# One large clear instead of six, a later one-hot row pick, and an addition moved from GpSimd to VectorE, in a two-layer diffusion trunk step

## The chip, the cores and the metric

The kernel runs on one core of one Trainium2 chip. The metric is device time in microseconds (us), median of the runs, lower is better. PE is TensorE (PEld its weight loads), DVE is VectorE, ACT is ScalarE, POOL is GpSimd, SP is SyncE. SPq, ACTq and POOLq are the DMA issues of an engine.

## The reference

A stream of 384 tokens (128 context, 256 latent) of width 1024 passes through two layers. What matters of each layer:

```python
h  = rms_norm(x) * (1 + scale1) + shift1
z  = h @ w_in                                # 1024 x 7680, nine blocks of 512 columns first
...                                          # gating, attention, DFT branches, merged @ w_out
h2 = rms_norm(x) * (1 + scale2) + shift2
y = zeros
for e in range(16):                          # each token goes to 2 of 16 experts
    a = silu(h2 @ w_g[e]) * (h2 @ w_u[e])
    y = y + gates[:, e:e+1] * (a @ w_d[e])
x = x + gate2 * y
```

shift, scale and gate come from a modulation product with w_mod, of which this kernel computes 512-column pieces between other work.

## The kernel before

Every engine has a program of its own, written out by hand, and all order between them comes from semaphores. Layers are numbered l = 0 and 1; I call them the first and the second.

**Weights.** A float32 weight is split into a high part (ACT copy to fp32r) and a low part (weight minus high part), and each product is three matmuls. Weights travel in pairs: one pair is 512 KB of weights in one of six raw buffers (RAW = 6). SP issues the load of a pair when the buffer's former pair has its low part made. In the dense part of a layer, ACT makes the high part (L1327) and POOL the low part (L1945, 2.4 us each), in a ring of three (RING). In the expert part, ACT makes the high part (L1822) and DVE the low part (`expert_lo`, L2438), in a ring of six (RING_MOE). Pairs are counted from 0 in each part; I write pair 6 for the seventh.

**SP's order at the start of a layer's dense part** (L506 to L532). Pairs 0 to 5 are loaded; then come `const_loads` (first layer only) or a wait for the former layer's end (second layer), and `small_loads`: four rows of q and k norms, then lamv, rope0, anorm, ws (all 128 partitions), then three DFT tables (L488), then pair 6 and so on. On the way, after pairs 20, 22, ... 30, SP issues six DMAs (L525) that each write 512 KB of zeros to `part_rows`, a table of 768 x 1024 in HBM.

**ACT beside it** (L1547 to L1560). In order: high parts up to pair 5, evacuation of the first block, high part of pair 6, a copy for modulation block 6, then the issue of two 1 MB loads `own<-w_mod` for modulation block 7 (`own_load`, L1350), then high parts of pairs 7, 8, 9. PE uses those two loads right after pair 6 (`mod_part`, L631, in `beside_dense`), both halves, before it goes on with pair 7.

**Experts.** The tokens of an expert are picked by a one-hot matrix `pick` that DVE compares (`make_pick`, three instructions, L2444), PE multiplies with token numbers (`token_sums`, L1151), DVE copies out (`slot_rows`), and POOL uses for a gather. `make_pick(e + 3)` belongs to expert e. PE asks for the token sums of expert e + 3 after two of the eight up pairs that it works through in `expert(e)`. For expert 3, `make_pick(3, 3)` stands in the DVE program ahead of the low parts 5 to 8 of the head. Results of the first 14 experts are written by POOL with indirect DMAs to `part_rows`, two rows for each token, which is why it must be zero. POOL waits for the zeros at L1974.

**The end of a layer.** After the last scatter, POOL issues six loads of 512 KB: for each of three token tiles t, first rows to `y`, second rows to `y_second` (L1986). POOL then adds y_second to y (L1989), and DVE, which has finished its expert work with `turned_pick` (L2455), waits for `parts_added`, multiplies by the gate (L2557) and adds to x (L2558). After those six instructions DVE reads a flag (`second_pass`), makes the low part of the last expert's output (L2619), and only then can PE do the last combining matmuls (L1312).

Of the kernel before, what the change touches and what calls it, by code (L numbers as in the profile page):

```python
# [21 lines left out]
ALU = mybir.AluOpType  # L22
AX = mybir.AxisListType

P = 128
DEPTH = 2
D = 1024
NT = 3
T = NT * P
# [7 lines left out]
NE = 16  # L37
# [82 lines left out]
DENSE0, DENSE_CHUNK0 = [p for p, _ in _DENSE], [c for _, c in _DENSE]  # L120
# [32 lines left out]
def bank_of(u):  # L153
# [17 lines left out]
R_NORM2 = R_MERGED + KD  # L171
AUX_ROUNDS = R_NORM2
ROW = D + 2 * NE
CLEAR_AT = 20
LOOSE = NE - 2
NO_TOKEN = 2 * T

# [16 lines left out]
    yb_hi=HEADS, yb_ready=HEADS, merged_done=6, mT_hi=KD, mT_ready=KD, x_mid=NT,  # L194
    logit_acc=1, logit_copied=1, score_done=1, mask_done=1, slot_acc=1, slot_done=1, flag_ready=1,
    h2_copied=NT, h2_out=16 * (NT + 1), gate_ready=1,
    pick_ready=NE, idx_acc=NE, idx_ready=NE, pickT_ready=2, scattered0=16 * LOOSE // 2, scattered1=16 * LOOSE // 2, zeroed=16 * 6, parts_in=16 * 2, parts_added=NT, X_acc=NE + 1, xe_hi=NE + 1, xe_ready=NE + 1,
    gathered0=16 * NE // 2, gathered1=16 * NE // 2, silu_done=NE,
    a_done=NE, eT_acc=NE, eT_hi=NE, eT_ready=NE, out_hi=NE + 1, out_ready=3,
    comb_acc=COMBINED, comb_done=COMBINED, x_ready=NT,  # L200
# [17 lines left out]
def build(nc, io):  # L218
    sems = {}

    def sem(name):
        if name not in sems:
            sems[name] = nc.alloc_semaphore(name)
        return sems[name]

    def at(name, l, k):

        return l * PER[name] + CREDIT.get(name, 0) + k
# [79 lines left out]
    y = place("y", [P, NT, D], F32, r_vv)  # L308
# [61 lines left out]
    part_rows = nc.dram_tensor("part_rows", (2 * T, D), F32).ap()  # L370
# [8 lines left out]
    class Chain:  # L379
# [5 lines left out]
        def link(self, ins):  # L385
            self.n += 1
            ins.then_inc(self.sem, 1)
            self.eng.wait_ge(self.sem, self.n)
# [27 lines left out]
    def is_expert(e, n):  # L416

        return isinstance(e, int) and e == n
# [37 lines left out]
    def sync_program(sp):  # L456
# [18 lines left out]
        def small_loads(l):  # L475

            rows = [(lamv[:, :, :], io["lambda_qk"][bass.ds(l, 1), :, :].broadcast_to([P, 4, DQ])),
                    (rope0[:, :, :, :], io["t_rope"]),
                    (anorm[:, :], io["a_norm_w"][bass.ds(l, 1), :].broadcast_to([P, W])),
                    (ws[:, :, :], io["a_w_s"][bass.ds(l, 1), :, :, :].rearrange("a g p q -> p (a g) q"))]  # L480
            for i, name in enumerate(("q_norm_w", "k_norm_w")):
                for m in range(MAPS):
                    sp.dma_start(qkn[:, i, m, :], io[name][bass.ds(l, 1), :].broadcast_to([P, DQ])
                                 ).then_inc(sem("qkn_in"), 16)
            for dst, src in rows:
                sp.dma_start(dst, src).then_inc(sem("small_in"), 16)
            for dst, src in ((dft_lat, io["t_dft_lat"]), (dft_pr, io["t_dft_pr"]), (dft_ch, io["t_dft_ch"])):
                sp.dma_start(dst[tuple([slice(None)] * len(dst.shape))], src).then_inc(sem("dft_in"), 16)  # L488

# [16 lines left out]
        for l in range(DEPTH):  # L506
            p = DENSE0[l]
            for kind, which, half, pairs in USES:
                for k in range(pairs):
                    c = PAIR_CHUNK[p]  # L510
                    if p < FIRST_PAIRS:
                        p += 1
                        continue
                    if kind == "in":
                        load(c, w_in, l * D + 2 * P * k, which * W)
                    elif kind == "gate":
                        load(c, w_in, l * D + 2 * P * k, IN_COLS - 3 * D + which * D + half * W)
                    elif kind == "br":
                        load(c, w_br[which], l * pairs * 2 * P + 2 * P * k, half * W)
                    else:  # L520
                        load(c, w_out, l * D + 2 * P * k, half * W)
                    p += 1
                    i, odd = divmod(p - DENSE0[l] - CLEAR_AT, 2)
                    if 0 <= i < 6 and odd == 0:
                        sp.dma_start(part_rows[i * P:(i + 1) * P, :], io["t_zeros"].broadcast_to([P, D])).then_inc(sem("zeroed"), 16)  # L525
                    if p == DENSE0[l] + RAW:
                        if l == 0:
                            for dst, src in const_loads():
                                sp.dma_start(dst, src).then_inc(sem("const_in"), 16)  # L529
                        else:  # L530
                            sp.wait_ge(sem("x_ready"), at("x_ready", l, 0))
                        small_loads(l)  # L532
            for b in beside_router(l):
                for part in range(2):
                    if not in_own_buffer(*b, part):
                        load_mod(*b, part)

            def load_up(e, i, q):

                place = expert_chunk(l, 0, q)[0]  # L540
                src = (w_eg, w_eu)[i // 4]
                sp.dma_start(raw[:, place, :, :],
                             src[bass.ds((l * NE + e) * D + i % 4 * 2 * P, 2 * P), :].rearrange("(p k) n -> p k n", k=2)
                             ).then_inc(landed[place], 16)

            def load_down(e, i, q):

                place = expert_chunk(l, 0, q)[0]
                if is_expert(e, NE - 1):
                    src = w_ed[bass.ds((l * NE + e) * W + i % 2 * 2 * P, 2 * P), i // 2 * W:(i // 2 + 1) * W].rearrange("(k p) n -> p k n", p=P)  # L550
                else:
                    src = w_ed[bass.ds((l * NE + e) * W + i * P, P), :].rearrange("p (k n) -> p k n", k=2)
                sp.dma_start(raw[:, place, :, :], src).then_inc(landed[place], 16)

            for i in range(HEAD):
                if i < RAW:
                    for name, value in released(MOE_CHUNK0[l] + i - RAW).items():
                        sp.wait_ge(sem(name), value)
                else:
                    split(l, 0, i - RAW)  # L560
                load_up(0, i, i)

            def expert(e, k):
                last = is_expert(e, NE - 1)
                for j in range(4 if last else PAIRS_EXPERT):
                    split(l, e, HEAD + j - RAW)
                    if last or j >= 8:
                        load_down(e, j % 4 if last else j - 8, HEAD + j)
                    else:
                        load_up(e + 1, j, HEAD + j)  # L570

            expert_loop(sp, expert)

            def turn(e, b):
                for i in range(6):
                    sp.wait_ge(sem(f"over_dve{l}"), over_at("dve", e, b, OVER_DVE["pick"] if i == 0 else OVER_DVE[f"c{i - 1}"]))
                    src = (w_eg, w_eg, w_eu, w_eu, w_ed, w_ed)[i]
                    row = (l * NE + e) * (D if i < 4 else W) + (i % 2 * W if i < 4 else 0)
                    col = 0 if i < 4 else (i % 2) * W
                    sp.dma_start(raw[:, 0:2, :, :].rearrange("p c k n -> p (c k) n"), src[bass.ds(row, 4 * P), col:col + W].rearrange("(k p) n -> p k n", p=P)  # L580
                                 ).then_inc(sem(f"over_dma{l}"), 16)

            second_pass(sp, l, turn)
# [1356 lines left out]
    def gpsimd_program(pool):  # L1940
# [10 lines left out]
        for l in range(DEPTH):  # L1951
# [19 lines left out]
                                        bounds_check=last_part, oob_is_err=False).then_inc(sem(name), 16)  # L1971

            last_part = pool.to_reg(2 * T - 1)
            pool.wait_ge(sem("zeroed"), at("zeroed", l, 16 * 6))  # L1974
            for e in range(3):
                fetch_rows(e, e)
            for e in range(LOOSE):
# [5 lines left out]
            for t in range(NT):  # L1983
                both = part_rows[2 * P * t:2 * P * (t + 1), :].rearrange("(p s) n -> p s n", s=2)
                for s, dst in enumerate((y[:, t, :], y_second[t][:, :])):
                    pool.dma_start(dst, both[:, s, :]).then_inc(sem(f"parts_in{t}"), 16)  # L1986
            for t in range(NT):
                pool.wait_ge(sem(f"parts_in{t}"), at("parts_in", l, 32))
                pool.tensor_tensor(y[:, t, :], y[:, t, :], y_second[t][:, :], ALU.add).then_inc(sem("parts_added"), 1)  # L1989


    def vector_program(dve):
# [40 lines left out]
        for l in range(DEPTH):  # L2033
# [407 lines left out]
            def make_pick(e, k):  # L2441

                for t in range(NT):
                    ins = dve.tensor_scalar(pick[:, k % 2, t, :], iota[:, 0:P], slot[:, t, bass.ds(e, 1)], None, ALU.is_equal)  # L2444
                ins.then_inc(sem("pick_ready"), 1)
# [48 lines left out]
            def expert(e, k):  # L2494
# [5 lines left out]
                    turned_pick(e, k)  # L2500
                    return

                if more_picks and not is_expert(e, 0):
                    make_pick(e + 3, k + 3)
                expert_lo(e, 14)
                act_lo(e)
# [37 lines left out]
            expert_lo(0, 3)  # L2544
            expert_lo(0, 4)
            slot_rows(2, 2, ps[:, 0, 0:2])
            make_pick(3, 3)
            for q in range(5, 9):
                expert_lo(0, q)
            rows_lo(1, 1, at("xe_hi", l, 3))  # L2550
# [2 lines left out]
                expert_lo(0, q)  # L2553
            expert_loop(dve, expert)
            for t in range(NT):
                dve.wait_ge(sem("parts_added"), at("parts_added", l, t + 1))
                link(dve.tensor_tensor(y[:, t, :], y[:, t, :], gbc[:, 1, min(t, 1), :], ALU.mult))  # L2557
                link(dve.tensor_tensor(x[:, t, :], x[:, t, :], y[:, t, :], ALU.add))  # L2558

# [170 lines left out]
```

## Time and profile before

| | |
|---|---|
| runs | 1676.59, 1677.47, 1672.98 us; median 1676.59 |
| profiled execution | 1676.59 us; its span 1674.8 us, so 1.8 us lie around the span |
| busy share of the span | PE 95%, PEld 75%, DVE 64%, ACT 55%, POOL 31% |
| mean granted TensorE clock | 0.979 of full |
| HBM read and written | 378.52 MB and 27.89 MB |

The span is the time from the first to the last instruction. The granted clock is given as a share of 2.4 GHz; 0.50 is the 1.2 GHz level. Times in rows count from the start of the span.

### The profile page before, as it was taken

Reading aid. Unit: us, or ns where it says so; the run is one execution under the profiler, and the core shown is the slowest. Engines: PE = TensorE matmul, PEld = TensorE weight load, DVE = VectorE, ACT = ScalarE, POOL = GpSimd, SP = SyncE. Lnnn points to the kernel's source line nnn. Section 1 sums busy time; section 2 is a strip of 40 time slices with the busy share of each in tenths; the row PEclk is TensorE's granted clock in tenths of the full one; section 3 lists DMA queues with packets and bytes.
Section 4 is the critical chain, followed back from the end, with each engine's and each line's share of the span. In section 5 each row is a group of like instructions: output and inputs, shape, how many; then the busy total and the mean of one; then the engine's idle time right before and its main releaser. Section 6 shows DMA issues by size and latency. Waiting matters only on the chain.

```text
span 1674.8 us, 21627 instructions
## 1 busy us (share of the span) xinstructions
PE 1583.9 (95%) x7771; PEld 1248.7 (75%) x7771; DVE 1070.0 (64%) x1519; ACT 926.0 (55%) x1284; POOL 515.1 (31%) x253
## 2 busy tenths in 40 slices
PE   7899999989998999999879999999999999999996
PEld 5577777877774788888767777777777677888884
DVE  2216546673344899999862257377433579999998
ACT  3343445434334788888735343444352567888882
POOL 2334554443520111111134445544444111111112
PEclk9899999999998999999989999999999999999998
DMA  9754442344358999999947543432443479999994
GB/s 362 260 189 145 132 126 89 101 132 138 113 178 303 341 352 367 359 364 364 356 158 249 185 154 102 138 90 86 145 148 114 162 259 366 359 369 365 362 352 184
DMA packets 153311, 381.70 MB, mean 228 GB/s; under 512 B 20612, under 2 KB 26374, under 8 KB 153212
## 3 DMA queue, kind: packets, MB, share of 16 engines
q1 hardware_dynamic: 122704, 325.32, 56.0%
q10 hardware_dynamic: 20140, 36.56, 6.2%
q0 software_dynamic: 10368, 18.51, 3.0%
q8 instruction: 60, 0.98, 0.2%
q14 instruction: 39, 0.32, 0.1%
HBM read 378.52 MB, written 27.89 MB: 243 GB/s over the span
## 4 chain that ended last, share of the span: by engine, by line
PE 75%; DVE 9%; DMA 7%; ACT 4%; issue 2%; SPq 2%; POOL 1%; ACTq 0%; DVEq 0%; POOLq 0%
PE ps L598 61%; PE ps L607 4%; DVE wxl L2438 2%; PE ps L631 2%; PE ps L944 2%; DMA raw<-w_e_down 2%; PE ps L972 1%; DMA own<-w_mod 1%; PE ps L878 1%; DMA raw<-w_e_up 1%; DVE uv L2213 1%; DMA y_second<-part_rows 1%; ACT wh L1327 1%; SPq L529 1%; PE ps L650 1%
## 5 line engine op out<-in xcount | busy, mean ns | idle before, releaser
L1945 POOL TENSOR_TENSOR wl<-raw,wh 128x1024 fp32r<-128x1024 f32 x168 | 410.0, 2443 | 539.0 <-ACT wh L1327 538.7
L2438 DVE TENSOR_TENSOR wxl<-raw,wxh 128x1024 fp32r<-128x1024 f32 x384 | 461.9, 1221 | 48.0 <-ACT wxh L1822 36.9
L1822 ACT ACTIVATE wxh<-raw 128x1024 fp32r<-128x1024 f32 x384 | 405.0, 1059 | 107.1 <-PE ps L598 70.3
L598 PE MATMUL ps<-wxh,xeT 128*128 128x512 f32 x1024 | 351.1, 405 | 4.1 <-issue 2.9
L1327 ACT ACTIVATE wh<-raw 128x1024 fp32r<-128x1024 f32 x168 | 176.6, 1055 | 241.0 <-PE ps L598 237.4
L598 PE MATMUL ps<-wh,hTh 128*128 128x512 f32 x720 | 294.1, 408 | 6.6 <-DVE hTl L2060 4.7
L598 PE MATMUL ps<-wh,hTl 128*128 128x512 f32 x720 | 282.5, 392 | 0.0
L598 PE MATMUL ps<-wl,hTh 128*128 128x512 f32 x720 | 282.2, 392 | 0.0
L598 PEld LDWEIGHTS ps<-wxh,xeT 128*128 128x128 f32 x1024 | 195.9, 191 | 45.9 <-issue 4.3
L598 PE MATMUL ps<-wxl,xeT 128*128 128x512 f32 x512 | 202.2, 395 | 0.0
L598 PEld LDWEIGHTS ps<-wh,hTh 128*128 128x128 f32 x720 | 136.4, 189 | 40.7 <-issue 7.9
L598 PEld LDWEIGHTS ps<-wh,hTl 128*128 128x128 f32 x720 | 136.1, 189 | 29.7
L598 PEld LDWEIGHTS ps<-wl,hTh 128*128 128x128 f32 x720 | 136.5, 190 | 27.7 <-issue 0.5
L598 PE MATMUL ps<-wxh,eaT 128*128 128x512 f32 x480 | 153.2, 389 | 0.0
L1959 POOL DMA_INDIRECT xg<-h_rows,slot_index x32 | 51.2, 1600 | 208.5 <-DVE slot_token L2451 167.1
L598 PEld LDWEIGHTS ps<-wxl,xeT 128*128 128x128 f32 x512 | 98.0, 191 | 18.1 <-issue 0.5
L598 PEld LDWEIGHTS ps<-wxh,eaT 128*128 128x128 f32 x480 | 90.1, 188 | 18.6
L598 PE MATMUL ps<-wxl,eaT 128*128 128x512 f32 x240 | 93.4, 389 | 0.0
L1968 POOL DMA_INDIRECT part_rows<-oe_row_odd,slot_dest x14 | 14.7, 1048 | 191.5 <-ACT oe_row_odd L1849 191.5
L1968 POOL DMA_INDIRECT part_rows<-oe_row_even,slot_dest x14 | 14.8, 1054 | 172.7 <-ACT oe_row_even L1849 172.7
L598 PE MATMUL ps<-wh,mT 128*128 128x512 f32 x192 | 61.5, 398 | 0.0
L598 PE MATMUL ps<-wh,ybT 128*128 128x512 f32 x192 | 61.0, 393 | 0.0
(264 smaller groups left out, 2169.2 us busy)
## 6 DMA issues: line engine op xcount, KB each, us to landing
raw<-w_e_gate SPq DMA_DIRECT2D x128, 512.0 KB, 5.9
raw<-w_e_up SPq DMA_DIRECT2D x128, 512.0 KB, 5.4
raw<-w_e_down SPq DMA_DIRECT2D x128, 512.0 KB, 5.5
raw<-w_in SPq DMA_DIRECT2D x120, 512.0 KB, 3.8
own<-w_mod ACTq DMA_DIRECT2D x27, 1024.0 KB, 8.7
raw<-w_mod SPq DMA_DIRECT2D x36, 512.0 KB, 5.0
raw<-w_br_b SPq DMA_DIRECT2D x16, 512.0 KB, 3.8
raw<-w_out SPq DMA_DIRECT2D x16, 512.0 KB, 3.8
```

The lines of the kernel that those rows point to most:

```text
L529: sp.dma_start(dst, src).then_inc(sem("const_in"), 16)
L598: ins = pe.matmul(out, act_hl[i], w_hl[j], start=start and n == 0, stop=stop and n == 2)
L607: return pe.transpose(out, in_, ident[0:n, 0:n])
L631: last = pe.matmul(ps[32 * j:32 * j + 32, bank, :], cs[:, 4 * half + j, :], w[:, j, :], start=half == 0, stop=half == 1 and not (n in GATE ...
L650: pe.matmul(ps[:, bank, :], selb[:, g, :], modrow[:, slot, :], start=True, stop=True).then_inc(sem("gate_acc"), 1)
L944: last = pe.matmul(out, qT[rows, t * P:(t + 1) * P], keys, start=True, stop=True)
L1327: act.activation(wh[:, p % RING, :, :], raw[:, c % RAW, :, :], ACT.Copy).then_inc(sem("hi_done"), 1)
L1822: act.activation(wxh[:, q % RING_MOE, :, :], raw[:, place, :, :], ACT.Copy).then_inc(sem("hi_done"), 1)
L1945: pool.tensor_tensor(wl[:, p % RING, :, :], raw[:, PAIR_CHUNK[p] % RAW, :, :], wh[:, p % RING, :, :].bitcast(F32), ALU.subtract).then_inc( ...
L1959: pool.indirect_dma_start(xg[:, k % 2, :], None, h2_rows[:, :], bass.IndirectOffsetOnAxis(ap=slot_index[:, k % 4:k % 4 + 1], axis=0), boun ...
L1968: pool.indirect_dma_start(part_rows[:, :], bass.IndirectOffsetOnAxis(ap=slot_dest[:, k % 4:k % 4 + 1], axis=0), oe_rows[k % 2][:, :], None ...
L2438: dve.tensor_tensor(wxl[:, q % RING_MOE, :, :], raw[:, expert_chunk(l, 0, q)[0], :, :], wxh[:, q % RING_MOE, :, :].bitcast(F32), ALU.subtr ...
```

## The change

Three edits. The six clears of 512 KB after pairs 20 to 30 become one clear of 3 MB (all 768 rows) in `small_loads`, between ws and the DFT tables; the semaphore counts follow. `make_pick(3, 3)` leaves the head and is done at the start of DVE's `expert(0)`, as for all other experts, behind the low parts 9 to 13 and ahead of low part 14. The addition of y_second to y leaves POOL; DVE waits for the loads itself and does it as the first of three instructions for each tile.

```diff
+            sp.dma_start(part_rows[:, :], io["t_zeros"].broadcast_to([2 * T, D])).then_inc(sem("zeroed"), 16)
             for dst, src in ((dft_lat, io["t_dft_lat"]), (dft_pr, io["t_dft_pr"]), (dft_ch, io["t_dft_ch"])):
...
-                    i, odd = divmod(p - DENSE0[l] - CLEAR_AT, 2)
-                    if 0 <= i < 6 and odd == 0:
-                        sp.dma_start(part_rows[i * P:(i + 1) * P, :], io["t_zeros"].broadcast_to([P, D])).then_inc(sem("zeroed"), 16)
...
-            pool.wait_ge(sem("zeroed"), at("zeroed", l, 16 * 6))
+            pool.wait_ge(sem("zeroed"), at("zeroed", l, 16))
...
-            for t in range(NT):
-                pool.wait_ge(sem(f"parts_in{t}"), at("parts_in", l, 32))
-                pool.tensor_tensor(y[:, t, :], y[:, t, :], y_second[t][:, :], ALU.add).then_inc(sem("parts_added"), 1)
...
-                if more_picks and not is_expert(e, 0):
+                if more_picks:
                     make_pick(e + 3, k + 3)
...
             slot_rows(2, 2, ps[:, 0, 0:2])
-            make_pick(3, 3)
             for q in range(5, 9):
                 expert_lo(0, q)
...
             for t in range(NT):
-                dve.wait_ge(sem("parts_added"), at("parts_added", l, t + 1))
+                dve.wait_ge(sem(f"parts_in{t}"), at("parts_in", l, 32))
+                link(dve.tensor_tensor(y[:, t, :], y[:, t, :], y_second[t][:, :], ALU.add))
                 link(dve.tensor_tensor(y[:, t, :], y[:, t, :], gbc[:, 1, min(t, 1), :], ALU.mult))
                 link(dve.tensor_tensor(x[:, t, :], x[:, t, :], y[:, t, :], ALU.add))
```

## Rows read from the trace of the kernel before

**Rows 1.** Windows: length, busy PE PEld DVE ACT POOL, PEclk, DMA share, GB/s.

```profile
79.00:500.00 421.00, 408.35 (x1980) 319.84 (x1980) 205.48 (x303) 178.66 (x312) 180.75 (x74) 0.99 0.43 134
584.00:832.00 248.00, 247.36 (x1174) 204.41 (x1172) 233.96 (x284) 204.31 (x214) 35.91 (x30) 1.00 0.97 359
```

**Rows 2.** Source line L525, the clears: durations in ns, and times to landing.

```profile
L525 SPq DMA_DIRECT2D part_rows<-t_zeros x12: 497/502/665, 105.6 to 988.8; - x12
...
DMA to landing us min/median/max: 4.5/5.2/8.0
```

**Rows 3.** Timeline of SP, first layer: start, duration, what.

```profile
44.83 2.45 SPq L488 DMA_DIRECT2D dft_lat<-t_dft_lat  x1
...
51.06 22.80 SPq L467 DMA_DIRECT2D raw<-w_in  x10
```

**Rows 4.** Windows of the first layer's start.

```profile
45.00:50.00 5.00, 3.73 (x17) 2.86 (x18) 3.79 (x4) 2.00 (x5) 2.39 (x1) 1.00 0.12 38
50.00:55.00 5.00, 5.00 (x23) 3.93 (x22) 1.02 (x2) 1.82 (x3) 2.39 (x1) 1.00 0.83 272
...
60.00:65.00 5.00, 5.00 (x24) 4.14 (x23) 0.00 (x0) 2.50 (x3) 3.10 (x2) 1.00 1.05 386
```

**Rows 5.** The chain that ended last, 0 to 125 us: start, length, what.

```profile
51.06 9.68 DMA raw<-w_in
...
61.19 14.40 DMA own<-w_mod
...
75.63 1.94 PE ps L631 x8
```

**Rows 6.** Timelines of SP, ACT and PE, second layer's start.

```profile
872.04 58.73 SPq L467 DMA_DIRECT2D raw<-w_in  x14
...
891.58 1.07 ACT L1327 ACTIVATE wh<-raw 128x1024 fp32r<-128x1024 f32 x1
892.02 1.99 ACTq L1350 DMA_DIRECT2D own<-w_mod  x2
...
904.38 1.92 PE L631 MATMUL ps<-own,cs 128*32 128x512 f32 x16
```

**Rows 7.** Timelines of DVE and PE, and a window, where the experts begin.

```profile
553.08 6.89 DVE L2438 TENSOR_TENSOR wxl<-raw,wxh 128x1024 fp32r<-128x1024 f32 x6
...
555.96 0.39 PE L1151 MATMUL ps<-tokens_r,pick 128*128 128x2 f32 x3
...
575.85 0.67 DVE L2444 TENSOR_SCALAR pick<-iota,slot 128x128 fp32r<-128x128 f32 x3
...
576.58 0.80 PE L1151 MATMUL ps<-tokens_r,pick 128*128 128x2 f32 x3 [2.05 <-DVE pick L2444]
...
580.00:585.00 5.00, 5.00 (x16) 3.93 (x15) 2.33 (x2) 3.03 (x4) 0.81 (x1) 0.66 0.99 394
...
1366.88 6.89 DVE L2438 TENSOR_TENSOR wxl<-raw,wxh 128x1024 fp32r<-128x1024 f32 x6
...
1369.75 0.39 PE L1151 MATMUL ps<-tokens_r,pick 128*128 128x2 f32 x3
...
1390.90 0.49 PE L1151 MATMUL ps<-tokens_r,pick 128*128 128x2 f32 x3 [2.56 <-DVE pick L2444]
```

**Rows 8.** Timelines of DVE and POOL at the ends of both layers.

```profile
836.04 0.74 DVE L2455 TENSOR_SCALAR pickT<-iota,slot_token 128x384 fp32r<-128x384 f32 x1
...
838.22 3.21 POOL L1989 TENSOR_TENSOR y<-y,y_second 128x1024 f32<-128x1024 f32 x1 [1.66 <-DMA y_second<-part_rows]
...
842.79 3.27 DVE L2558 TENSOR_TENSOR x<-x,y 128x1024 f32<-128x1024 f32 x1
...
847.35 1.23 DVE L2558 TENSOR_TENSOR x<-x,y 128x1024 f32<-128x1024 f32 x1
...
1646.84 0.62 DVE L2455 TENSOR_SCALAR pickT<-iota,slot_token 128x384 fp32r<-128x384 f32 x1
...
1657.80 1.23 DVE L2558 TENSOR_TENSOR x<-x,y 128x1024 f32<-128x1024 f32 x1
```

More of the change, by code:

```diff
@@ L173 @@
 ROW = D + 2 * NE
-CLEAR_AT = 20
 LOOSE = NE - 2
@@ L196 @@
     h2_copied=NT, h2_out=16 * (NT + 1), gate_ready=1,
-    pick_ready=NE, idx_acc=NE, idx_ready=NE, pickT_ready=2, scattered0=16 * LOOSE // 2, scattered1=16 * LOOSE // 2, zeroed=16 * 6, parts_in=16 * 2, parts_added=NT, X_acc=NE + 1, xe_hi=NE + 1, xe_ready=NE + 1,
+    pick_ready=NE, idx_acc=NE, idx_ready=NE, pickT_ready=2, scattered0=16 * LOOSE // 2, scattered1=16 * LOOSE // 2, zeroed=16, parts_in=16 * 2, X_acc=NE + 1, xe_hi=NE + 1, xe_ready=NE + 1,
     gathered0=16 * NE // 2, gathered1=16 * NE // 2, silu_done=NE,
```

## The prediction, made before the changed kernel was run

> **What bounds the kernel now.** I read the windows by stage first. In the dense part PE is busy for 408 of 421 us while the DMA engines are busy 0.43 of the time; in the expert part PE is busy for 247.4 of 248 us, with DMA at 0.97 and DVE at 234 [rows 1]. So the kernel is bound by TensorE, and the change can only move the time where PE is idle or where it becomes idle. I then read the chain of waits around each of the three edits, the timelines of SP, ACT, DVE and PE there, and the windows for the granted clock and the DMA rate. Three places matter: the start of each layer, where SP's queue is full; the first expert of each layer; and the end of each layer, where PE waits for DVE.
>
> The measurement tells a change from none from about 0.3% on, here 5.0 us.
>
> **The clear, six into one and earlier.** What goes: six issues of 0.50 us in each layer, which land in 4.5 to 8.0 us [rows 2]. They stand where DMA is busy 0.43 of the time and SP waits for buffers anyway [rows 1]. The cover is this idle DMA time; the gain is 0 (were it gone, six times 1.36 us, the time of 0.524 MB at 386 GB/s, would come up, but no wait of the chain there is a DMA).
>
> What comes: 768 rows of 4 KB, 3.15 MB, into SP's queue ahead of the three DFT tables and pairs 6, 7, 8 and on. The DFT tables are used after pair 13, so they have time; the pairs are the question.
>
> First layer. SP issues the first DFT table at 44.83 and pair 6 at 51.06 [rows 3]. Pair 6 lands 9.68 us later, at 60.74, ACT is waiting for it, and behind it in ACT's order stands the issue of the two modulation loads, at 61.19 at the latest. These land 14.40 us later, and at 75.63 PE starts on the second of them [rows 5]. From 55 on DMA is full, 386 GB/s [rows 4]. So pair 6 is on the path through ACT: late is first pair 6, then its high part, then the modulation load, then PE. The whole clear at 386 GB/s takes 3.15 / 0.386 = 8.2 us. Some of it fills a hole: in 50 to 55 DMA moved 272 GB/s where 386 fit, 0.57 MB or 1.5 us [rows 4]. Cost 8.2 - 1.5 = **6.7 us**. The load on the queue behind pair 6 is the same as before, only later, so I let the modulation load keep its 14.4 us. Low end: the hole in 45 to 50 (38 GB/s) is filled too, another 1.74 MB or 4.5 us, leaving 2.2. High end: nothing is filled, 8.2, and PE, idle for longer, then runs longer at the 1.2 GHz level; the one fall whose clock the rows show cost 3.4 us (below, [rows 7]), and I allow 3 more, 11.2 in all.
>
> Second layer. Pair 6 is issued at 872.04, and ACT makes its high part only at 891.58, without waiting for DMA; the modulation loads are issued at 892.02 and used at 904.38 [rows 6]. That is 19.5 us for a pair that needed 9.7 when the queue was full [rows 5]; 8.2 more make 17.9. Cost **0**, with 1.6 us to spare. The modulation loads have 12.4 us, and 14.4 were needed in the full queue of the first layer, but the queue is by then some 3 us further; bounds 0 to 2.
>
> On this the Trainium skill ("DMA: Bandwidth & Descriptors", Bandwidth) says to batch DMAs to 1 MiB or more for 75% or more of peak, with 425 GB/s measured for 16 MB. By it the merged clear would take an estimated 3.15 / 0.425 = 7.4 us instead of 8.2, and the sum would be 0.8 us lower. Here loads of 512 KB already run at 386 GB/s when queued back to back, so I use the row.
>
> **The later pick.** The three compares cost the same wherever they stand; what changes is who waits. PE reaches the token sums of expert 3 at 555.96 in the first layer and 1369.75 in the second, without a wait. The low parts 9 to 14 are one row of six in 6.89 us, from 553.08 and from 1366.88 [rows 7]. In the new order the pick comes behind the fifth of them: 553.08 + 5 x 1.15 + 0.67 (the three compares of a pick) = 559.5, and 1366.88 + 5 x 1.15 + 0.67 = 1373.3 [rows 7]. PE stands 3.5 us in each layer, and with it pairs 10 to 13 and, behind those, ACT, whose ring they free. What it took from the head (0.6 us ahead of low parts 5 to 8) gains 0, because DVE waits for ACT shortly afterwards.
>
> But this wait displaces another. Now PE waits 2.05 us before 576.58, and 2.56 us before 1390.90, for the pick of expert 4 [rows 7]. It would arrive there at 574.5 + 3.5 = 578.0 and at 1388.3 + 3.5 = 1391.9, and that pick, late by 0.6 to 1 us, should be there. So PE is later by 578.0 - 576.6 = 1.4 and by 1391.9 - 1390.9 = 1.0: **2.4 us**. The clock: after the old wait it was 0.66 of full from 580 to 585 [rows 7], and as low in the 5 us before, 3.4 us lost in 10; in the second layer, where I have no such row, I take half of that, 1.7. I assume that the new wait costs the same and the old goes with its wait. Bounds: no fall after the new waits, 2.4 - 5.1 = -2.7; a fall as long as the first layer's in both, 2.4 + 1.7 = 4.1.
>
> **The addition on DVE.** Now the six instructions of DVE run from the end of pickT (836.78) to 848.58, with a 3.27 us addition beside a POOL addition that is otherwise 1.23 [rows 8]. After: nine instructions at 1.25 us (1.23 and a step to the next [rows 8]) are 11.25 us. They start where pickT ends, at 836.78 and 1647.46, and end at 848.03 and 1658.71, against 848.58 and 1659.03 [rows 8]. The loads are there: the second tile's landed at 838.22, and DVE wants it at 840.5. Gain 0.55 + 0.32 = **-0.9 us**. Bounds: 0 if a load is late; -1.5 if pickT, which takes 0.74 and 0.62 beside POOL, loses 0.3 in each layer too. It hides behind nothing: PE waits for what stands behind it.
>
> The Trainium skill ("SBUF — State Buffer", SBUF: two separate sides) calls the port pair that DVE and GpSimd share an exclusive lock, where the loser fully blocks. The addition of 3.27 us beside POOL's agrees: 2.04 us more than the 1.23 of the one alone. By it, with two such blocked additions in a layer, leaving POOL out returns an estimated 2 x 2.04 = 4.1 us and DVE takes over 3 x 1.25 = 3.75, a gain of 0.3 in a layer; the sum would be 0.3 us higher.
>
> **Sum.** 6.7 + 0 + 2.4 - 0.9 = +8.2 us. The profiled execution is 1676.59, with 1.8 us around its span, and equals the median: 1676.6 + 8.2 = **1684.8 us**, slower by 0.49%.
>
> **Rivals.**
> - *The clear is hidden* (not slower). From 45 to 50 DMA moves 38 GB/s, 0.12 busy, though much is issued [rows 4]. If the clear's packets fill it, pair 6 is late by 2.2 us or less, and the sum is 2.2 + 2.4 - 0.9 = +3.7 or less: 1678 to 1680.3. It decides at 3.5 us of delay, below which the sum stays under 5.0. Against: whatever keeps the queue slow there stands ahead of the clear, and SP is held 2.45 us at the next issue [rows 3].
> - *The second layer pays too.* If its queue drains like the first, with 14.4 us for the modulation loads behind a backlog, or a full queue's wait on pair 6, 2 to 7 us more: 1687 to 1692. For: only 1.6 us of margin. Against: three pairs, not six, stand behind the clear, since buffers are not free.
> - *The pick pays back.* PE's new wait is not followed by a low clock, while the old one's low clock goes: 6.7 - 2.7 - 0.9 = +3.1, 1679.7, no change to be told. Against: waits of 2.05 and 2.56 us were both followed by one.
> - *The clears mattered where they stood*, and their leaving gives something back: against it is that no DMA stands on the chain there; at most a few us, 1680.
>
> **How the numbers follow.** Forecast (1681.6 to 1688.5) 0.60; clear hidden 0.16; second layer pays 0.11; pick pays back 0.10; clears mattered 0.03. Slower by over 0.3%: 0.60 + 0.11 + a part 0.04 of the others = 0.75. Within: 0.21. Faster: 0.04, for causes that I don't see. The range takes in the rivals to 1678.5 below, and 1690 above; left out are the lower part of the hidden clear and the upper end of the second layer.
>
> **What would show it.** In the chain, pair 6 of the first layer landing at 66 to 69 and PE's modulation product near 82 instead of 75.63; no DMA wait near 891 to 905; a PE wait on pick of 3.5 us at the third expert's token sums and none at the fourth's, in both layers; DVE's nine instructions at the end back to back, 1.25 us each. I am wrong if pair 6 lands before 64, if the clear runs on fewer DMA engines than the six did, or if the old wait for pick stays behind the new one.

## The result and the profile after

The changed kernel takes 1704.78 us (median of 4 runs, 1697.9 to 1706.21) beside 1677.03 of the kernel before. The ratio is 1.0161, 95% interval 1.0129 to 1.0194: 21 to 32 us slower. I had forecast 8.2 us slower, with a range that ended at 1690. The direction was right, the size wrong by a factor of three.

The profiled execution took 1699.66 us (span 1697.9), 23.1 us more than that of before. To see where they arise I compared the starts of the same matmuls, in order, in both traces. The product is late by 10.3 us at 85.95 in the first layer. When the first weight matmul of the second layer starts (877.62, before 870.93) 6.7 remain; behind that layer's product it is 18.2, and it ends at 23.2. So there are two losses, of 10 and of 11.5 us, both where a layer starts. The rest comes and goes in small steps; the table further down has it by stages.

The dense part and the expert part, shifted by 10 us, are as before [rows 1]. Windows of the changed kernel; length, busy PE PEld DVE ACT POOL, PEclk, DMA share, GB/s:

```profile
89.00:510.00 421.00, 408.54 (x1982) 320.02 (x1981) 205.30 (x302) 178.47 (x312) 180.77 (x74) 0.99 0.39 126
594.00:842.00 248.00, 246.53 (x1169) 203.61 (x1168) 234.86 (x286) 205.46 (x216) 36.17 (x31) 1.00 0.98 365
```

**First layer's start.** The chain that ended last; start, length, what. It has the same links as [rows 5]:

```profile
53.61 17.25 DMA raw<-w_in
70.88 0.39 ACT wh L1324
...
71.30 14.60 DMA own<-w_mod
...
85.95 1.94 PE ps L628 x8
```

Pair 6 is issued 2.55 us later than before and takes 17.25 us instead of 9.68. The modulation load keeps its length, 14.60 instead of 14.40, only later. What matters is the rate of the queue while the clear is in it. Windows of the changed kernel in both layers:

```profile
55.00:60.00 5.00, 5.00 (x30) 2.73 (x29) 2.61 (x14) 1.86 (x5) 0.29 (x1) 1.00 1.11 280
60.00:65.00 5.00, 5.00 (x24) 4.13 (x23) 0.00 (x0) 0.00 (x0) 0.00 (x0) 1.00 0.94 220
...
890.00:895.00 5.00, 4.86 (x23) 3.73 (x22) 3.26 (x8) 2.80 (x5) 2.90 (x2) 1.00 0.98 193
```

In the two slow windows the DMA engines are nearly as busy as in [rows 4], 0.98 and 0.94 against 1.05, but move 193 and 220 GB/s instead of 386. Packet by packet the trace has the 4 KB packets at a mean of 0.16 to 0.19 us in the first 4 us, then at 0.22 to 0.42 us for some 10 us, in both layers. The source line of the clear:

```profile
L486 SPq DMA_DIRECT2D part_rows<-t_zeros x2: 2205/2540/2876, 45.2 to 872.3; - x2
...
DMA to landing us min/median/max: 22.3/25.7/29.2
```

**Second layer's start.** Here I had forecast no cost. Timelines of SP, ACT and PE; the bracket is the idle time ahead and what ended it:

```profile
872.29 2.88 SPq L486 DMA_DIRECT2D part_rows<-t_zeros  x1
875.21 7.68 SPq L488 DMA_DIRECT2D dft_lat<-t_dft_lat  x1
...
884.42 32.35 SPq L466 DMA_DIRECT2D raw<-w_in  x10
```

```profile
904.85 1.06 ACT L1324 ACTIVATE wh<-raw 128x1024 fp32r<-128x1024 f32 x1 [6.50 <-DMA raw<-w_in]
904.86 0.94 ACTq L1347 DMA_DIRECT2D own<-w_mod  x2
```

```profile
914.62 1.07 PE L628 MATMUL ps<-own,cs 128*32 128x512 f32 x8 [1.83 <-DMA own<-w_mod]
919.72 1.94 PE L628 MATMUL ps<-own,cs 128*32 128x512 f32 x8 [4.03 <-DMA own<-w_mod]
```

SP is held 7.68 us at the issue behind the clear. Pair 6 is issued at 884.42, which is 12.4 us later than in [rows 6], with PE late by only 6.7. It takes 20.4 us. ACT waits 6.50 us for it, issues the modulation loads just then, and PE waits 1.83 and 4.03 us for these. The clock then stands at or near its 1.2 GHz level for two windows (0.55 and 0.50). The first line is the kernel before behind the same product, at full clock; the other two are the changed kernel:

```profile
905.00:910.00 5.00, 5.00 (x36) 3.39 (x25) 0.00 (x0) 2.87 (x5) 2.36 (x1) 1.00 0.64 175
917.00:922.00 5.00, 2.28 (x10) 0.62 (x11) 0.00 (x0) 0.28 (x1) 0.00 (x0) 0.55 0.41 144
922.00:927.00 5.00, 5.00 (x16) 4.23 (x17) 0.00 (x0) 1.98 (x4) 0.00 (x0) 0.50 0.46 142
```

**The pick.** Timeline of PE, token sums of experts 3 and 4 in each layer, the counterpart of [rows 7]:

```profile
568.93 0.49 PE L1148 MATMUL ps<-tokens_r,pick 128*128 128x2 f32 x3 [3.36 <-DVE pick L2438]
588.82 0.49 PE L1148 MATMUL ps<-tokens_r,pick 128*128 128x2 f32 x3
...
1392.15 0.80 PE L1148 MATMUL ps<-tokens_r,pick 128*128 128x2 f32 x3 [3.46 <-DVE pick L2438]
1413.57 0.49 PE L1148 MATMUL ps<-tokens_r,pick 128*128 128x2 f32 x3
```

New waits of 3.36 and 3.46 us, and no wait where 2.05 and 2.56 stood. The clock behind the wait in the second layer, in the kernel before (first line), in the changed kernel (second) and in experiment 4 below, which has the same later pick (third):

```profile
1392.00:1396.00 4.00, 4.00 (x12) 3.10 (x12) 3.30 (x6) 1.55 (x3) 1.03 (x1) 0.57 0.99 369
1392.00:1399.00 7.00, 6.85 (x18) 5.56 (x19) 4.32 (x7) 2.30 (x3) 0.99 (x1) 0.51 1.01 396
1378.00:1388.00 10.00, 9.87 (x48) 8.35 (x49) 9.37 (x14) 6.60 (x7) 0.99 (x1) 1.00 0.98 385
```

**The end of a layer.** Timeline of DVE, first layer, the first and the last of nine instructions (compare [rows 8]):

```profile
844.03 0.41 DVE L2449 TENSOR_SCALAR pickT<-iota,slot_token 128x384 fp32r<-128x384 f32 x1
844.36 1.22 DVE L2550 TENSOR_TENSOR y<-y,y_second 128x1024 f32<-128x1024 f32 x1
...
854.43 1.23 DVE L2552 TENSOR_TENSOR x<-x,y 128x1024 f32<-128x1024 f32 x1
```

They run back to back from 844.36 to 855.66, 11.3 us; the six of before took 11.8 us from the end of pickT. pickT itself takes 0.41 instead of 0.74.

### The profile page after: what moved, and what is told of

Same layout as the page of the kernel before. It is cut to its first block, busy times and chain, and to the rows that moved or that the text cites. A ratio compares the mean times of both kernels' runs of the same rounds, so it can differ in the third digit from the quotient of the medians.

```text
span 1697.9 us, 21617 instructions
## 1 busy us (share of the span) xinstructions
PE 1590.2 (94%) x7771; PEld 1251.0 (74%) x7771; DVE 1070.0 (63%) x1525; ACT 926.4 (55%) x1284; POOL 496.1 (29%) x247
## 4 chain that ended last, share of the span: by engine, by line
PE 73%; DVE 10%; DMA 9%; ACT 4%; SPq 3%; issue 2%; POOL 0%; DVEq 0%; ACTq 0%; POOLq 0%
PE ps L595 59%; PE ps L604 4%; DVE wxl L2432 2%; DMA raw<-w_in 2%; PE ps L628 2%; DMA own<-w_mod 2%; DMA raw<-w_e_up 2%; PE ps L941 2%; DMA raw<-w_e_down 1%; ACT wxh L1819 1%; PE ps L969 1%; SPq L488 1%; PE ps L875 1%; DVE uv L2207 1%; ACT wh L1324 1%
## 5 line engine op out<-in xcount | busy, mean ns | idle before, releaser
L595 PEld LDWEIGHTS ps<-wh,hTh 128*128 128x128 f32 x720 | 137.7, 191 | 51.5 <-POOL wl L1942 10.5
L2123 DVE TENSOR_REDUCE qst<-qsq 128x16 f32<-128x1024 f32 x12 | 14.6, 1219 | 85.8 <-ACT qsq L1536 85.8
```

The source lines that it names most:

```text
L595: ins = pe.matmul(out, act_hl[i], w_hl[j], start=start and n == 0, stop=stop and n == 2)
```

## The experiments

Each ratio is to the kernel before as it was timed in the same session (medians 1673.4 to 1675.5 us).

**1. The clear alone.** Kernel before, with this of the change:

```diff
+            sp.dma_start(part_rows[:, :], io["t_zeros"].broadcast_to([2 * T, D])).then_inc(sem("zeroed"), 16)
...
-                        sp.dma_start(part_rows[i * P:(i + 1) * P, :], io["t_zeros"].broadcast_to([P, D])).then_inc(sem("zeroed"), 16)
```

> Only the merged, earlier clear is made; pick and addition stay as before. Theory 1 (the clear is nearly the whole loss: in the trace of the changed kernel PE is 10.3 us late after the first layer's modulation product and another 11.6 us late after the second layer's): +19 to +24 us, pair 6 landing near 70 in the first layer. Theory 2 (the three edits add up differently, the later pick carries a good part): +12 to +17 us. My prediction's own terms: +6.7 us.

Measured: 1700.79 us, ratio 1.0137 (1.0102 to 1.0171), +23 us by the ratio. Theory 1: the clear is nearly the whole loss. My own +6.7 is excluded.

**2. The pick alone.** Kernel before, with:

```diff
-                if more_picks and not is_expert(e, 0):
+                if more_picks:
...
-            make_pick(3, 3)
```

> Only the pick of expert 3 is made later. Theory 1 (a new PE wait of some 3.5 us, the old one gone, clock about even): +2 to +4 us, with PE waiting for pick at 556 to 560. Theory 2 (the delay is absorbed, because in the last experts PE waits for weights anyway, as 1.8 us of it seemed to be in the changed kernel's first layer): 0 to +1 us.

Measured: 1681.87 us, ratio 1.0036 (1.0016 to 1.0055), +2.7 to +9.2 us. The waits are there again (3.36 and 3.35 us) and the old ones gone. Theory 2 is out; the value lies above theory 1's and mine, the interval reaches into both.

**3. The addition alone.** Kernel before, with:

```diff
-                pool.tensor_tensor(y[:, t, :], y[:, t, :], y_second[t][:, :], ALU.add).then_inc(sem("parts_added"), 1)
...
+                link(dve.tensor_tensor(y[:, t, :], y[:, t, :], y_second[t][:, :], ALU.add))
```

> Only the addition moves from POOL to DVE. Theory 1 (nine instructions of 1.25 us instead of six, of which some stretched beside POOL, and pickT 0.3 us shorter too): -1 to -2 us. Theory 2 (DVE's longer list costs what POOL took): 0 to +1 us.

Measured: 1669.13 us, ratio 0.9976 (0.9955 to 0.9998), -7.5 to -0.3 us. A gain, as theory 1 says; its size is not pinned down.

**4. Pick and addition, clears as before.** The edits of 2 and 3 together.

> The changed kernel with the six clears where they were. Theory 1 (clear is nearly the whole loss): within 0 to +3 us of the kernel before. Theory 2 (pick carries a good part): +5 to +10 us.

Measured: 1679.32 us, ratio 1.0016 (0.9995 to 1.0037). Theory 1 gave 0 to +3, theory 2 +5 to +10; it is +2.7 with an interval of -0.8 to +6.2, nearer to theory 1. Against experiment 2 the addition is worth 0.2% here, 3.4 us, with intervals that overlap.

**5. A source of 768 distinct rows.** The changed kernel, with a table of 3 MB of zeros as source:

```diff
-            sp.dma_start(part_rows[:, :], io["t_zeros"].broadcast_to([2 * T, D])).then_inc(sem("zeroed"), 16)
+            sp.dma_start(part_rows[:, :], io["t_zeros"]).then_inc(sem("zeroed"), 16)
```

> The changed kernel, but the clear copies 768 distinct rows of zeros in HBM instead of one row of 4 KB 768 times. In the changed kernel the clear's 4 KB packets take 0.16 us at first and then 0.25 to 0.45 us, in both layers (median of all 0.18, 193 to 246 GB/s for some 8 us). Theory S (it is the single source row that is slow): the packets stay at 0.16 to 0.18 us, the clear takes 8 to 9 us instead of 15, PE's first-layer modulation product comes near 79 to 80 instead of 85.95, the second layer's loss shrinks from 11.6 to some 3 us; 12 to 15 us faster than the changed kernel, that is +10 to +14 us over before. Theory W (writing a long run is what is slow): packets and times as in the changed kernel, +24 to +30 us.

Measured: 1690.91 us, ratio 1.0107 (1.0075 to 1.0139), +12.6 to +23.3 us: between the two. The trace is clearer. The clear moves in 48 packets of 64 KB now, all started within 8 us and the last one ended after 10.5; the second layer's start loses 2.0 us instead of 11.6, the first's 8.3 instead of 10.0. But two things changed at once, the source and the size of the packets. Experiment 9 parts them.

**6. Six clears at the new place.** The changed kernel, with:

```diff
+            for i in range(6):
+                sp.dma_start(part_rows[i * P:(i + 1) * P, :], io["t_zeros"].broadcast_to([P, D])).then_inc(sem("zeroed"), 16)
```

> The changed kernel with the clear at its new place but as six DMAs of 512 KB one behind the other. Theory D (the way the 3 MB are divided, 48 rows to each DMA engine, makes them slow; the single 512 KB clears of before had 0.16 us packets throughout): 0.16 us packets, a clear of 8 to 9 us, +10 to +14 us over before. Theory W (the amount written at a stretch): as the changed kernel, +24 to +30 us.

Measured: 1699.78 us, ratio 1.0170 (1.0137 to 1.0203), as the changed kernel. Windows of this kernel's first layer:

```profile
55.00:60.00 5.00, 5.00 (x31) 2.71 (x30) 2.47 (x14) 1.86 (x5) 0.00 (x0) 1.00 1.04 264
60.00:65.00 5.00, 5.00 (x24) 4.14 (x23) 0.00 (x0) 0.00 (x0) 0.00 (x0) 1.00 1.04 186
```

Engines full, 186 GB/s. The same six DMAs that landed in 4.5 to 8.0 us where they stood apart [rows 2] are slow when they follow each other (4 KB packets at a mean of 0.27 us in the first layer). So it is not the merging, nor how 3 MB are divided: theory D is out.

**7. One large clear where the first of the six stood.** The changed kernel, with the clear issued after pair 20:

```diff
+                    if p == DENSE0[l] + CLEAR_AT:
+                        sp.dma_start(part_rows[:, :], io["t_zeros"].broadcast_to([2 * T, D])).then_inc(sem("zeroed"), 16)
```

> The changed kernel with the one large clear issued after pair 20, where the first of the six stood. Theory P (the place is the loss: at the new place pair 6 and two modulation loads wait behind it): as pick and addition alone, 0 to +5 us over before, although the clear takes 15 us there too. Theory M (merging is the loss, wherever it stands): PE waits for pairs 21 to 24 in both layers, 5 to 10 us each, +12 to +22 us.

Measured: 1677.90 us, ratio 1.0021 (1.0001 to 1.0042), as experiment 4: theory P. Windows, and the line on the clears' landing. From first to last packet the clear takes 15.5 us, longer than at the new place (12.3 to 12.6), and nobody is seen to wait for it: PE's one wait there, 0.48 us, is for ACT's `mcol`, and the kernel before has it too, as long:

```profile
110.00:115.00 5.00, 5.00 (x31) 3.78 (x24) 0.00 (x0) 0.78 (x3) 3.57 (x2) 1.00 0.97 177
115.00:120.00 5.00, 4.52 (x22) 3.18 (x21) 0.80 (x2) 1.12 (x2) 2.34 (x1) 1.00 1.04 186
```

```profile
DMA to landing us min/median/max: 18.4/18.5/18.5
```

**8. DFT tables later.** Experiment 3, with the three tables issued after pair 9:

```diff
-            for dst, src in ((dft_lat, io["t_dft_lat"]), (dft_pr, io["t_dft_pr"]), (dft_ch, io["t_dft_ch"])):
...
+                    if p == DENSE0[l] + RAW + 4:
+                        for dst, src in ((dft_lat, io["t_dft_lat"]), (dft_pr, io["t_dft_pr"]), (dft_ch, io["t_dft_ch"])):
```

> The kernel before with the addition on DVE and the three DFT tables issued after pair 9 instead of ahead of pair 6. If what stands ahead of pair 6 sets PE's start on the first layer's modulation product (75.63 before, after 4.12 us of waiting and ahead of a stretch at the 1.2 GHz level), then taking 0.77 MB and three issues that held SP 6.2 us away from it gives -4 to -9 us in the first layer and nothing in the second, beside the -6 us measured for the addition alone. If pair 6 is not the bound but the two modulation loads' own bandwidth, -6 us stays as it was.

Measured: 1671.02 us, ratio 0.9985 (0.9967 to 1.0003): no more than experiment 3. Pair 6 landed at 57.87 instead of 60.74, and PE's product began at 72.98; some 2 us in that stage, not 4 to 9, and less than a measurement tells. A miss.

**9. Distinct rows in 4 KB packets.** Experiment 5, with a table whose rows are longer than what is copied:

```diff
+            sp.dma_start(part_rows[:, :], io["t_zeros"][:, 0:D]).then_inc(sem("zeroed"), 16)
```

> As the kernel with 768 distinct source rows, but each row of the table is 256 bytes longer than what is copied, so that the rows can't be joined into the 64 KB packets which that kernel had and the packets are of 4 KB again, as in the changed kernel. Theory S (the one source row is slow): packets of 0.16 to 0.18 us throughout, the second layer's start loses 2 to 4 us instead of 11.6, +14 to +20 us over before. Theory B (packets of 4 KB are slow in a long row of writes, whatever they read): packets of 0.25 to 0.45 us again after the first 4 us, 9 to 12 us lost in the second layer's start, +24 to +30 us.

Measured: 1687.41 us, ratio 1.0075 (1.0046 to 1.0104), +7.7 to +17.4 us. Windows of this kernel, to be set beside the changed kernel's and experiment 6's:

```profile
55.00:60.00 5.00, 5.00 (x29) 3.27 (x22) 2.47 (x14) 1.29 (x5) 0.00 (x0) 1.00 1.03 376
60.00:65.00 5.00, 4.66 (x21) 3.54 (x19) 0.00 (x0) 0.00 (x0) 0.00 (x0) 1.00 1.04 358
...
890.00:895.00 5.00, 4.87 (x24) 3.46 (x26) 4.97 (x15) 1.27 (x2) 2.46 (x1) 1.00 1.00 345
```

And ACT at pair 6 in the second layer:

```profile
896.83 1.06 ACT L1324 ACTIVATE wh<-raw 128x1024 fp32r<-128x1024 f32 x1 [0.47 <-DMA raw<-w_in]
```

Same place, same bytes written, same packet size, another source: 345 to 376 GB/s, packets of 0.16 to 0.22 us, 3.15 MB in 9.3 to 9.5 us instead of 12.3 to 12.6 in the changed kernel and 15.5 in experiment 7. (These are times from the first to the 768th packet of 4 KB; at the new place 128 packets of another load are among them, so they are bounds from below.) The second layer's start loses 2.3 us. Theory S: a source of one 4 KB row is what is slow. But SP stood 7.12 us at the issue behind this clear as well, and the first layer's start still loses 8.9 us.

**10. Modulation loads first.** The changed kernel, with in ACT's program:

```diff
-            hi_to(7)
             mod_row(l, 6, 0, 6)
             own_load(l, 7)
+            hi_to(7)
```

> The changed kernel with the issue of the two modulation loads ahead of ACT's high part of pair 6, not behind it. Theory Q (the clear's delay reaches PE in two steps: pair 6 itself, and the modulation loads that ACT issues only when pair 6 has landed): loads issued near 58 instead of 71.3 in the first layer and near 899 instead of 904.86 in the second, PE's products 5 to 7 us and 6 to 9 us earlier than in the changed kernel, +12 to +18 us over before. Theory R (it is only the queue's total of bytes, whatever the order of issue): no more than 3 us earlier than the changed kernel, +23 to +28 us.

Measured: 1691.39 us, ratio 1.0103 (1.0069 to 1.0136), +17 us. Timelines of ACT and PE, second layer:

```profile
899.60 0.95 ACTq L1347 DMA_DIRECT2D own<-w_mod  x2
907.31 1.06 ACT L1324 ACTIVATE wh<-raw 128x1024 fp32r<-128x1024 f32 x1 [7.12 <-DMA raw<-w_in]
```

```profile
916.77 1.92 PE L628 MATMUL ps<-own,cs 128*32 128x512 f32 x16
```

The loads no longer make PE wait; the second layer's start loses 4.8 us instead of 11.6. In the first layer nothing is gained: PE's product comes at 87.48, since now the pairs are late. Theory Q holds for the second layer; in the first, rival R does.

**11. Addition and loads first, clears and pick as before.** Experiment 3 with the edit of 10.

> The kernel before with the addition on DVE and the two modulation loads issued ahead of pair 6's high part; clears and pick as before. The loads go out when PE is done with the block before, near 57.4 instead of 61.2: PE's product 2 to 4 us earlier in the first layer, with the stretch at the 1.2 GHz level shorter or the same, nothing in the second layer. -8 to -12 us against before. Rival (bytes alone count): -6 us, as the addition alone.

Measured: 1666.04 us, ratio 0.9944 (0.9923 to 0.9966), -5.7 to -12.9 us: faster than the kernel before and the changed one. PE, first layer's start, and the window that follows (compare 75.63 and the 4.12 us of waiting before):

```profile
72.24 1.07 PE L631 MATMUL ps<-own,cs 128*32 128x512 f32 x8 [1.75 <-DMA own<-w_mod]
```

```profile
75.00:85.00 10.00, 10.00 (x46) 8.27 (x45) 2.44 (x2) 7.17 (x10) 2.76 (x2) 1.00 0.72 263
```

The shorter wait is followed by a full clock.

**12. The same with the tables later.**

> The same, and the three DFT tables issued after pair 9. Both pair 6 and the loads are then early. -9 to -14 us against before if the two add up; -6 to -9 us if something else sets PE's start there, since the tables alone gave some 2 us in the first layer's start by the trace and nothing measurable.

Measured: 1666.93 us, ratio 0.9945 (0.9924 to 0.9965). The tables add nothing.

**All traces together.** Single executions differ where nothing was changed, by stretches at the 1.2 GHz level that come in one and not in the next: the kernel before has a granted clock of 0.52 from 532 to 539, experiment 2, some 3 us ahead there, 1.00 from 530 to 537. The table therefore takes five stages apart: the time between the same two matmuls, less that of the kernel before, us, worked out from the starts of PE's instructions.

| kernel | start, first layer | experts begin, first | end, first | start, second | experts begin, second |
|---|---|---|---|---|---|
| changed | 10.0 | -0.4 | -1.4 | 11.6 | 2.3 |
| 1 clear | 14.1 | -1.3 | 1.7 | 11.9 | 0.0 |
| 2 pick | 0.6 | -0.3 | -0.8 | 0.0 | 1.8 |
| 3 addition | 0.6 | -3.4 | -1.6 | 0.0 | -2.3 |
| 4 pick, addition | 1.3 | -0.4 | -2.0 | 0.0 | -0.9 |
| 5 wide source | 8.3 | -0.4 | -1.9 | 2.0 | 1.1 |
| 6 six early | 12.8 | -2.0 | -2.1 | 9.6 | 1.9 |
| 7 one late | 1.1 | -0.4 | -2.1 | 0.0 | 2.3 |
| 8 tables later | -1.3 | -3.6 | -1.5 | 0.0 | -0.4 |
| 9 padded source | 8.9 | -0.4 | -0.5 | 2.3 | 2.3 |
| 10 loads first | 11.6 | -0.4 | -1.6 | 4.8 | 1.6 |
| 11 addition, loads | -4.1 | -1.7 | -1.0 | 0.0 | -2.5 |
| 12 addition, loads, tables | -3.9 | -1.7 | -2.2 | 0.0 | -1.5 |

The eight traces with the later pick have means of -0.6 and +1.6 us where the experts begin, the six without (that of before with its 0 among them) -2.0 and -1.1. That prices the pick at 1.4 + 2.7 = 4.1 us, with the luck of the clock in it: the values of the two groups overlap in both layers. The eleven with the addition on DVE have a mean of -1.6 at the first layer's end, the three without +0.3: 1.9 us gained there.

## Why the prediction was wrong

- **The path through ACT** (pair 6, its high part, the modulation load, PE) was right in both layers, link by link.
- **The first layer's 6.7 us** measured 10.0 to 14.1. The term at fault is "the whole clear at 386 GB/s takes 8.2 us". With the one row of the change it took 12.3 to 15.5. With distinct source rows it took 9.3 to 9.5 in experiment 9, and this stage cost 8.3 (experiment 5) to 8.9: so in the changed kernel 1.1 to 1.7 of the 3.3 us beyond my sum go with the source, and 1.6 to 2.2 with a clear that even so is over 1 us longer than 8.2 and a hole that was filled less than I took off for it. From 50 to 55 DMA moved 308 GB/s instead of 272 in the changed kernel, not 386.
- **"Second layer. Cost 0, with 1.6 us to spare"** is the step that failed, by 11.6 us. I had pair 6 landing 17.9 us after its old issue, with 19.5 us to spend. Against PE it went out 5.7 us later, since SP stood 7.68 us at the issue behind the clear, and took 20.4: 26.1 us. The size that was off is again the 8.2 us. With the distinct rows of experiment 9 it was 4.7 + 15.4 = 20.1 us: ACT waited 0.47 us for pair 6, and the stage lost 2.3 us, little over my bound of 2. SP stood 7.12 us there too. So of the 8.2 us between 17.9 and 26.1, 6.0 go with the source row, and SP's stand is not shown to be a cost of its own on top.
- What 6.50 us of waiting then cost was 11.6, since the modulation loads are issued behind it: PE waited 5.9 us and then ran at or near the 1.2 GHz level. Experiment 10 takes this second link away and 6.8 of the 11.6 us with it. I had named the rival ("the second layer pays too", 2 to 7 us more, 0.11) and priced it too low, because its price rested on the same rate.
- **The rate came from weight loads**, each of which reads its bytes once, and from clears of 512 KB that stood alone [rows 2]. Nothing in the rows bounded a re-read row over 3 MB; I took the rate as known and gave no upper bound beyond it. That is why the range was too narrow: with distinct rows (experiment 9) the whole change costs 7.7 to 17.4 us, and the 8.2 forecast lie inside.
- The Trainium skill ("DMA: Bandwidth & Descriptors", Bandwidth) advises batches of 1 MiB or more. The trace of this case does not agree for this transfer: the batch of 3 MB ran at 177 to 220 GB/s in its middle, about half of the 386 of 512 KB loads; the measurement decides, and merged or in six pieces it was the same.
- **The pick.** Waits forecast at 3.5 us measured 3.36 and 3.46, and the old ones went. Forecast +2.4 in all; the traces say +4.1, the timing +2.7 to +9.2. In the first layer it is +1.4, as forecast. In the second it is 2.7, not 1.0, and the assumption at fault is that the new wait costs the clock as much as the old. By the granted clock in the traces, six of the eight with the new wait stand at 1.2 GHz for 6.8 us around it in the second layer, one for 3.4 and one not at all; of the six with the old wait three do for 3.4 us and three not at all. In the first layer the two groups are nearly even.
- **The addition.** Forecast -0.9. The nine instructions run back to back as forecast, and the first layer's end gains 1.9 us by the traces; the timing of it alone, -0.3 to -7.5, holds both. The direction is right and the nine instructions are as described; the size was low and is not settled. The sum below counts the 1.9 us of the first layer alone.
- Sum by stages: 10 to 14 + 11.6 + 4.1 - 1.9 = 24 to 28 us, against 21 to 32 measured.

## What to carry to other kernels

A transfer's price is a rate of its own kind: before a DMA is moved to where the queue is full, look for a row that has the same source pattern, for as long a stretch, not one with the same bytes. On a queue that is full a load is late at its issue already (5.7 us against PE here), so reckon its landing and not its length; and follow what the late consumer itself issues: a wait of 6.5 us became 11.6 in this way. A fill that has 30 pairs of time belongs where the queue has room: at 177 GB/s it cost nothing measurable there.

## What the runs showed of the hardware

- A copy of one 4 KB row of HBM to many rows starts at 0.16 us for a packet and slows down: in experiment 7, where hardly another packet is mixed in, to 0.26 to 0.66 us (means of 1 us) after 2 us; at the new place to 0.22 to 0.42 us after 4 us. The DMA share stays near 1, at 177 to 220 GB/s. 768 distinct rows in packets of the same size run at 345 to 376 GB/s. The clears of 512 KB that stood alone have 128 packets each, with means of 0.16 to 0.19 us: they end before it shows. Whether it is the read itself or something that comes with it in the source's memory wasn't told apart.
- Distinct rows that lie one behind the other went in 64 KB packets (48 packets, 10.5 us from the first start to the last end for 3.15 MB), and with a gap between rows in 4 KB packets (9.3 to 9.5 us, a bound from below). The larger packets were not faster here.
- Whether a wait of PE is followed by the 1.2 GHz level does not go by the wait's length alone: 1.90 us in the first layer of experiment 12 was (0.72 from 571 to 577), 3.37 us in the second layer of experiment 4 was not (1.00 from 1378 to 1388).
